# Prompt attention scores from three fp32r passes over rounded parts, with the causal mask added by a matmul

**Trace summary.** One profiled execution on the slowest core, in us unless ns is written; L12 is line 12 of the kernel. 1 busy time (PEld: TensorE's weight loads), 2 busy tenths in 40 slices (PEclk: granted clock), 3 DMA queues, 4 the chain that ended last, 5 costly groups with the idle time before them and its releaser, 6 DMA issues.

```text
span 2551.5 us, 48222 instructions
## 1 busy us (share of the span) xinstructions
PE 2463.4 (97%) x19184; PEld 2394.1 (94%) x19184; DVE 1161.8 (46%) x1782; ACT 866.6 (34%) x1630; POOL 5.0 (0%) x20
## 2 busy tenths in 40 slices
PE   6999999999899999989999999999999999999998
PEld 5999999875899999978999999999999999999998
DVE  4444333555455555535444434444433654444422
ACT  3222223363455555523222223222222223322211
POOL 0000000000000000000000000000000000000000
PEclk9999999999999999989999999999999999999999
DMA  3333333210201111202333233333233332333332
GB/s 108 91 90 90 88 95 107 86 49 27 59 27 48 49 48 42 59 9 75 96 92 91 85 91 90 98 90 90 85 91 90 92 92 70 90 91 93 90 91 71
DMA packets 371956, 198.76 MB, mean 78 GB/s; under 512 B 31088, under 2 KB 368966, under 8 KB 371832
## 3 DMA queue, kind: packets, MB, share of 16 engines
q1 hardware_dynamic: 371812, 197.04, 26.7%
q10 hardware_dynamic: 20, 0.04, 0.0%
HBM read 194.20 MB, written 2.87 MB: 77 GB/s over the span
## 4 chain that ended last, share of the span: by engine, by line
PE 93%; DVE 3%; ACT 2%; issue 2%; DMA 0%; POOL 0%; ACTq 0%; DVEq 0%; POOLq 0%; SPq 0%
PE ps L380 24%; PE ps L382 23%; PE ps L384 23%; PE ps L1273 15%; PE ps L1203 1%; PE ps L1106 1%; PE ps L1215 1%; PE ps L1206 1%; PE ps L1131 1%; ACT sq L1545 1%; PE ps L1130 0%; DVE mxp L1175 0%; PE ps L855 0%; PE ps L856 0%; PE ps L857 0%
## 5 line engine op out<-in xcount | busy, mean ns | idle before, releaser
L369 DVE TENSOR_TENSOR w_lo<-raw,w_hi 128x1024 fp32r<-128x1024 f32 (+2 forms) x328 | 391.7, 1194 | 909.4 <-ACT w_hi L363 909.1
L380 PE MATMUL ps<-h_hi,w_hi 128*128 128x260 f32 x3392 | 690.0, 285 | 15.2 <-DVE h_lo L403 7.4
L384 PE MATMUL ps<-h_hi,w_lo 128*128 128x260 f32 x3392 | 687.3, 284 | 0.0
L382 PE MATMUL ps<-h_lo,w_hi 128*128 128x260 f32 x3392 | 686.4, 284 | 0.0
L363 ACT CAST w_hi<-raw 128x1024 fp32r<-128x1024 f32 (+2 forms) x328 | 336.2, 1025 | 784.4 <-PE ps L384 771.1
L380 PEld LDWEIGHTS ps<-h_hi,w_hi 128*128 128x128 f32 x3392 | 527.8, 190 | 18.0 <-issue 12.1
L384 PEld LDWEIGHTS ps<-h_hi,w_lo 128*128 128x128 f32 x3392 | 527.0, 190 | 0.0
L382 PEld LDWEIGHTS ps<-h_lo,w_hi 128*128 128x128 f32 x3392 | 525.7, 190 | 0.0
L380 PE MATMUL ps<-g_hi,w_hi 128*128 128x260 f32 x1408 | 284.2, 283 | 0.0
L382 PE MATMUL ps<-g_lo,w_hi 128*128 128x260 f32 x1408 | 283.0, 282 | 0.0
L384 PE MATMUL ps<-g_hi,w_lo 128*128 128x260 f32 x1408 | 283.0, 282 | 0.0
(11 more groups left out here) (296 smaller groups left out, 2042.3 us busy)
## 6 DMA issues: line engine op xcount, KB each, us to landing
raw<-in_w_ffn_gate SPq DMA_DIRECT2D x88, 512.0 KB, 3.8
raw<-in_w_ffn_up SPq DMA_DIRECT2D x88, 512.0 KB, 3.8
raw<-in_w_ffn_down SPq DMA_DIRECT2D x64, 512.0 KB, 3.9
cache<-in_cache_latent SPq DMA_DIRECT2D x128, 128.0 KB, 2.0
raw<-in_w_ffn_down SPq DMA_DIRECT2D x32, 384.0 KB, 3.3
raw<-in_w_conv_in SPq DMA_DIRECT2D x24, 512.0 KB, 3.7
raw<-in_w_o_attn SPq DMA_DIRECT2D x8, 512.0 KB, 4.0
cache<-in_cache_krope SPq DMA_DIRECT2D x128, 32.0 KB, 1.8
```

The lines of the kernel that those rows point to most:

```text
L369: nc.vector.tensor_tensor(w_lo[:, un.half, 0:n], src, w_hi[:, un.half, 0:n], ALU.subtract).then_inc(unit_lo_made, 1)
L380: nc.tensor.matmul(o[b], hi, mh[:, x0 + b * HALF:x0 + (b + 1) * HALF], start=start, stop=False)
L382: nc.tensor.matmul(o[b], hi, ml[:, x0 + b * HALF:x0 + (b + 1) * HALF], start=False, stop=False)
L384: mm = nc.tensor.matmul(o[b], lo, mh[:, x0 + b * HALF:x0 + (b + 1) * HALF], start=False, stop=stop)
```

**Timings so far.**

| | us |
|---|---|
| median of 3 runs (lowest to highest) | 2557.19 (2556.73 to 2558.88) |
| the profiled execution: its own time | 2553.28 |
| its span in the trace | 2551.5 |
| TensorE busy / VectorE busy / ScalarE busy, of the span | 2463.4 (97%) / 1161.8 (46%) / 866.6 (34%) |
| prompt attention: first score matmul (released by the last copy of the transposed keys, `k_r`, on ScalarE) | at 554.66 |
| prompt attention: last values product of the last head | at 641.41, for 3.80 |

**Computes.**

```python
SEQ, N_HEADS, QK_NOPE_DIM, QK_ROPE_DIM, V_HEAD_DIM, Q_BLOCK = 512, 8, 128, 64, 128, 128
    def attend_block(args):
        qb, blk = args
        sc = jnp.einsum('bqhd,bkhd->bhqk', qb, k).astype(jnp.float32) * ATTN_SCALE
        qpos = blk * Q_BLOCK + jnp.arange(Q_BLOCK, dtype=jnp.int32)
        sc = jnp.where(kpos[None, :] <= qpos[:, None], sc, -jnp.inf)
        p = jax.nn.softmax(sc, axis=-1).astype(v.dtype)
        return jnp.einsum('bhqk,bkhd->bqhd', p, v)
...
    return jnp.einsum('bshv,hvd->bsd', o, w_o), lat, kr
```

**Modification.** The queries and keys of a head are split into an fp32r part and a rest just ahead of the head: two casts on ScalarE and two subtractions on VectorE of 128 x 512 each, and twice as many for an even head, since the rotary parts are split for two heads together. A score tile is then six fp32r matmuls (three of 128 rows, three of 64) and a seventh, of 128 columns, that adds the mask as identity times mask; VectorE's addition of the mask goes away. The parts of the heads lie in `w_hi` and `w_lo`, so the first two units of the output projection, which were split ahead of the prompt attention, are now split inside the decode attention, and their loads are issued after the prompt attention.

```diff
--- before.py
+++ after.py
@@ -111,6 +111,8 @@
 
         ps = ctx.enter_context(nc.psum_tensor("ps", [P, 8, 512], F32))
         xT = sb("xT", [P, KD * T])
+        with ExitStack() as z:
+            rope_hl = sb("rope_hl", [P, RAW, UC], F32R, z)
         raw = sb("raw", [P, RAW, UC])
         w_hi = sb("w_hi", [P, 2, UC], F32R)
         w_lo = sb("w_lo", [P, 2, UC], F32R)
@@ -122,6 +124,9 @@
         inv = sb("inv", [P, T])
         causal = sb("causal", [P, P])
         own = sb("own", [DEC, DEC, H])
+        with ExitStack() as z:
+            ident_r = sb("ident_r", [P, P], F32R, z)
+            causal_r = sb("causal_r", [P, P], F32R, z)
         cosr = sb("cosr", [P, NT, RH])
         sinr = sb("sinr", [P, NT, RH])
         kr = inv[:, HD:HD + NT * ROPE].rearrange("p (t c) -> p t c", t=NT)
@@ -309,6 +314,7 @@
         qsb_made, qsT_made, qrp_made, qr_folded, qrT_made = (
             sem("qsb_made"), sem("qsT_made"), sem("qrp_made"), sem("qr_folded"), sem("qrT_made"))
         rows_made, k_copied = sem("rows_made"), sem("k_copied")
+        split_hi_made, split_done, masks_made = sem("split_hi_made"), sem("split_done"), sem("masks_made")
         os_hi_made, os_lo_made = (
             sem("os_hi_made"), sem("os_lo_made"))
 
@@ -839,10 +845,10 @@
                                  ).then_inc(cache_in[s][p // 4], 16)
 
             wo = a["w_o_attn"].rearrange("h v d -> (h v) d")
-            add_sp(sp, u0 + WO, wo, 0)
             sp.wait_ge(s_new_read, 1)
             sequence(0, 0)
             sp.wait_ge(attn_left, 1)
+            add_sp(sp, u0 + WO, wo, 0)
             sequence(1, 1)
             sp.dma_start(wuv_raw[:], wuv_src).then_inc(wuv_in, 16)
             with sp.Fori(1, DEC // 2) as it:
@@ -1119,23 +1125,72 @@
                 mm.then_inc(p_turned, 1)
 
             pe.wait_ge(job_read, J_END)
+            pe.wait_ge(masks_made, 2)
             for s in range(QT * H + 3):
                 if s < QT * H:
                     h, i = s // QT, s % QT
-                    c0 = DEC + i * P
-                    r = ROPE * (h % 2)
+                    qh, ql, kh, kl = head_parts(h)
+                    qrh, qrl, krh, krl = rope_parts(h)
+                    c = slice(i * P, (i + 1) * P)
                     nk = (i + 1) * P
+                    if i == 0:
+                        pe.wait_ge(split_done, h + 1)
                     if s >= 4:
                         pe.wait_ge(exp_made, s - 3)
-                    nc.tensor.matmul(ps[:, i, 0:nk], q_n[:, h, c0:c0 + P], k_n[:, h, 0:nk], start=True, stop=False)
-                    nc.tensor.matmul(ps[:, i, 0:nk], q_r[r:r + ROPE, h // 2, c0:c0 + P], k_r[r:r + ROPE, h // 2, 0:nk],
-                                     start=False, stop=True).then_inc(scores_made, 1)
+                    o = ps[:, i, 0:nk]
+                    nc.tensor.matmul(o, qh[:, c], kh[:, 0:nk], start=True, stop=False)
+                    nc.tensor.matmul(o, qh[:, c], kl[:, 0:nk], start=False, stop=False)
+                    nc.tensor.matmul(o, ql[:, c], kh[:, 0:nk], start=False, stop=False)
+                    nc.tensor.matmul(ps[:, i, i * P:nk], ident_r[:], causal_r[:], start=False, stop=False)
+                    nc.tensor.matmul(o, qrh[:, c], krh[:, 0:nk], start=False, stop=False)
+                    nc.tensor.matmul(o, qrh[:, c], krl[:, 0:nk], start=False, stop=False)
+                    nc.tensor.matmul(o, qrl[:, c], krh[:, 0:nk], start=False, stop=True).then_inc(scores_made, 1)
                 if s >= 6 and (s - 6) % 4 == 0:
                     values((s - 6) // 4)
                 if 2 <= s < QT * H + 2:
                     turn(s - 2)
 
-        def prompt_act(act):
+        def head_parts(h):
+            return (w_hi[:, h % 2, 0:SEQ], w_lo[:, h % 2, 0:SEQ], w_hi[:, h % 2, SEQ:], w_lo[:, h % 2, SEQ:])
+
+        def pair_parts(p):
+            q, k = rope_hl[:, p % 2, :], rope_hl[:, 2 + p % 2, :]
+            return q[:, 0:SEQ], q[:, SEQ:], k[:, 0:SEQ], k[:, SEQ:]
+
+        def rope_parts(h):
+            r = ROPE * (h % 2)
+            return [w[r:r + ROPE] for w in pair_parts(h // 2)]
+
+        def head_split_act(act, h):
+
+            qh, _, kh, _ = head_parts(h)
+            if h >= 2:
+                act.wait_ge(scores_made, QT * (h - 1))
+            nc.scalar.copy(qh, q_n[:, h, DEC:]).then_inc(split_hi_made, 1)
+            nc.scalar.copy(kh, k_n[:, h, :]).then_inc(split_hi_made, 1)
+            if h % 2 == 0:
+                qrh, _, krh, _ = pair_parts(h // 2)
+                nc.scalar.copy(qrh, q_r[:, h // 2, DEC:]).then_inc(split_hi_made, 1)
+                nc.scalar.copy(krh, k_r[:, h // 2, :]).then_inc(split_hi_made, 1)
+
+        def head_split_dve(dve, h):
+
+            qh, ql, kh, kl = head_parts(h)
+            dve.wait_ge(split_hi_made, 6 * (h // 2) + (4 if h % 2 == 0 else 6))
+            nc.vector.tensor_tensor(ql, q_n[:, h, DEC:], qh, ALU.subtract)
+            ins = nc.vector.tensor_tensor(kl, k_n[:, h, :], kh, ALU.subtract)
+            if h % 2 == 0:
+                qrh, qrl, krh, krl = pair_parts(h // 2)
+                nc.vector.tensor_tensor(qrl, q_r[:, h // 2, DEC:], qrh, ALU.subtract)
+                ins = nc.vector.tensor_tensor(krl, k_r[:, h // 2, :], krh, ALU.subtract)
+            ins.then_inc(split_done, 1)
+
+        def prompt_act(act, u0):
+            nc.scalar.copy(ident_r[:], ident[:]).then_inc(masks_made, 1)
+            nc.scalar.copy(causal_r[:], causal[:]).then_inc(masks_made, 1)
+            act.wait_ge(unit_used, u0 + WO)
+            act.wait_ge(job_read, J_END)
+            head_split_act(act, 0)
             for s in range(QT * H + 3):
                 if s < QT * H:
                     h, i = s // QT, s % QT
@@ -1145,6 +1200,8 @@
                         act.wait_ge(p_turned, s - 1)
                     nc.scalar.activation(pn[:, s % 2, 0:nk], ps[:, i, 0:nk], ACT.Exp, bias=nb[:, s:s + 1],
                                          scale=qs[:, i, h:h + 1], accum_out=sums[:, s:s + 1]).then_inc(exp_made, 1)
+                    if i == 0 and h + 1 < H:
+                        head_split_act(act, h + 1)
                 if 2 <= s < QT * H + 2:
                     e = s - 2
                     act.wait_ge(p_turned, e + 1)
@@ -1166,12 +1223,12 @@
             nc.vector.tensor_tensor(hv_lo[:, h, DEC:], ps[:, 6 + h % 2, :], hv_hi[:, h, DEC:], ALU.subtract).then_inc(o_lo_made, 1)
 
         def prompt_dve(dve, step):
+            head_split_dve(dve, 0)
             for s in range(QT * H + 1):
                 if s < QT * H:
                     h, i = s // QT, s % QT
                     nk = (i + 1) * P
                     dve.wait_ge(scores_made, s + 1)
-                    step.link(nc.vector.tensor_tensor(ps[:, i, i * P:nk], ps[:, i, i * P:nk], causal[:], ALU.add))
                     step.link(nc.vector.tensor_reduce(mxp[:, s:s + 1], ps[:, i, 0:nk], AX.X, ALU.max))
                     nc.vector.scalar_tensor_tensor(out=nb[:, s:s + 1], in0=mxp[:, s:s + 1], scalar=-1.0,
                                                    in1=qs[:, i, h:h + 1], op0=ALU.mult, op1=ALU.mult).then_inc(neg_made, 1)
@@ -1182,6 +1239,8 @@
                     step.link(nc.vector.reciprocal(rs[:, e:e + 1], sums[:, e:e + 1]))
                     nc.vector.tensor_scalar(pn[:, e % 2, 0:nk], pn[:, e % 2, 0:nk], rs[:, e:e + 1], None,
                                             ALU.mult).then_inc(pn_made, 1)
+                if s % QT == 1 and s // QT + 1 < H:
+                    head_split_dve(dve, s // QT + 1)
                 if s >= 8 and s % 4 == 0:
                     head_lo(dve, s // 4 - 2)
             head_lo(dve, H - 1)
@@ -1295,7 +1354,7 @@
                                           start=(c == 0), stop=(c == KC - 1))
             mm.then_inc(os_made, 1)
 
-        def decode_act(act):
+        def decode_act(act, hi):
             def latT(t, g):
                 act.wait_ge(t_made, g + 1)
                 if not (isinstance(g, int) and g < 2):
@@ -1346,6 +1405,8 @@
                             kr_hi(1 - s, 0, it + s)
                         if not (first and s == 0):
                             softmax_part(1 - s, 2 * it + s, t)
+                        if first and s == 1 and t in (4, 9):
+                            hi(t // 5)
                         squares(t, g, (PAGES + 1) * s + t + (t >= PAGES // 2))
 
             kr_hi(0, 0, 0)
@@ -1368,7 +1429,7 @@
                 pool.wait_ge(mx_made, count)
                 nc.gpsimd.partition_all_reduce(mxa[:], mx8[:], P, bass.bass_isa.ReduceOp.max).then_inc(mxa_made, 1)
 
-        def decode_dve(dve, step):
+        def decode_dve(dve, step, unit_lo):
             step.link(nc.vector.memset(sc[:, :, PAGES, :], NEG))
             step.link(nc.vector.memset(pr[:], 0.0))
             nc.vector.memset(cache1[:, :, ONE:ONE + 2], 1.0).then_inc(cache_ones[1], 1)
@@ -1454,6 +1515,8 @@
                             softmax_part(1 - s, b, t, g, 3 * (((PAGES + 1) * s + PAGES // 2) % 2))
```

(12 more changed lines are left out.)

**Forecast.** It took a loop through TensorE, VectorE and ScalarE, 10.3 us a head, as the bound, no engine being full. First split 5.2, tiles -1.4, heads about 0, decode 0.5 and clock 1.5 summed to +5.8 us: 2563 us, range 2552 to 2576.

**After the run.** The kernel needs nearly the same time, 0.20% more.

| | before | changed |
|---|---|---|
| median of 20 runs each, us (lowest to highest) | 2557.61 (2551.33 to 2560.82) | 2562.58 (2559.26 to 2565.69) |
| ratio, with its 95% interval | | 1.0020 (1.0013 to 1.0027) |
| span of the profiled execution, us | 2551.5 | 2557.5 |
| mean granted clock of the profiled execution | 0.986 | 0.983 |

The changed kernel is slower by 0.2%, 5.0 us. The timeline of the changed kernel shows the exposed first split: the last copy of the keys, the casts and subtractions of head 0 (one of four shown of each), and the first score.

The account below looks back on a forecast made before the run.

Parts of the forecast that it names:

- The first split delays the first score by 5.2 us: Before the first score: two mask casts (0.5), four casts (2.1) and four subtractions (2.4), hidden by nothing, delay it about 5.2 us.
- The mask casts: Two casts of the mask ahead of the first score, counted at 0.5 us of the first split's delay.
- The loop over the heads comes out at about 0: Prompt attention: four heads gain 0.3 us each, three lose 0.7 each, the last, without a split, gains about 1.2.
- Taking the mask off VectorE: Score loop: the mask was 0.31 us, of which 0.1 per head counts, as ScalarE takes over as the limit.
- The first four tiles win back 1.4 us: Start of the prompt attention: the four first tiles win back 1.4 us after the first split's delay.
- A lower clock costs 1.5 us: TensorE idles a little more, priced at 1.5 us of lower clock; it fell to 0.59 once already.
- The moved weight splits cost 0.5 us in the decode loop: Decode loop: the two weight splits moved into it may cost 0.5 us there.
- The other side, a gain to 2551 us if the later dip of the clock stays away: The dip from 625 us on, about 4.5 us, stays away and casts hide better: 2551 us; faster given 0.20.

**Why the prediction was right in its time and wrong in some of its terms.**

The main cause of the measured 5.0 us (ratio 1.0020) is the first split, which nothing hides, in two ways: as a wait of 5.1 us in front of the first score, and through TensorE's clock, which fell to 0.50 in that wait and stayed there through the first head. With that wait filled by five matmuls whose result is thrown away, all else as changed, the traced first head ran at 1.00, the mean clock was 0.985 or more in 12 of 12 executions (unfilled: 0.983 or less in 20 of 20), and the kernel took 1.0002 of the time of before. With a wait of nearly the same length (4.97 us) put into the kernel before, and nothing else, it took 1.0028 of it, and 10 of 12 executions were at 0.983 or less, where the kernel before had 10 of 23.

Step by step:

- **The first split delays the first score by 5.2 us: right.** Two mask casts, four casts and four subtractions took 5.1 us from the end of the last key copy to the first score (less than 0.1 before). Half of the 1024-wide casts and subtractions of the weight splits was the right price: the casts start 0.52 us apart and the subtractions 0.60. The mask casts, counted at 0.5 us, were mostly hidden behind the key copy.
- **The loop over the heads comes out at about 0: right in mechanism, sizes off by up to 0.2 us a head.** ScalarE's casts between the first and the second exponential set a head's length. With two casts a head went from 10.30 to 9.78 us (0.3 less was forecast), with four to 10.81 (0.7 more), without a split to 9.31 (1.2 less, a figure that was not worked out). The first two splits of the loop fall ahead of the first values product; behind it three heads with two casts, two with four and one without make -1.5 us, where the forecast's prices make -0.7. Taking the mask off VectorE is worth 0.25 to 0.28 us in a head with casts, where 0.1 was counted: with the mask put back there, heads with two and four casts took 10.03 and 11.09 us.
- **The first four tiles win back 1.4 us: wrong, and put without a reason.** The time from the first score to the first values product went from 11.7 to 18.0 us, since the clock was at 0.50. At full clock, with the wait filled, it was 11.9 us: nothing was won back even then, as casts and subtractions of the next heads' splits are already on the chain of the first head.
- **A lower clock costs 1.5 us: mis-sized, at about half.** In the traces the first head alone lost 6.1 us to the clock (18.0 us against 11.9 with the wait filled). In the medians it counts for less, since many executions of before have a low clock too. Between executions of the same low-clock kind the changed kernel is only 1.6 to 2.1 us slower than before; the other 3 us of the 5.0 go with losing the better kind (before: 25 of 52 at 0.985 or more, with a median of about 2553 us; changed: none of 20). One profile of before, of the better kind, did not show that these executions are only a part; that its own time was 2553.3 us and the median 2557.2 was the hint.
- **The moved weight splits cost 0.5 us in the decode loop: not seen.** The span of its key matmuls was 458.1 us before (650.8 to 1108.9) and 456.8 after (657.5 to 1114.3). In the three traced kernels that split these weights ahead of the loop it was 457.7 to 459.0 us, in the five that split them inside it 456.8 to 457.7.
- **The other side, a gain to 2551 us if the later dip of the clock stays away, did not come.** The dip of before cost about 4.5 us in its trace, as forecast (23.55 us from the sixth values product to the last, 617.86 to 641.41, where one head of 10.30 us and a last stretch of 8.79 us make 19.1 at full clock). The profiled execution of the changed kernel has only a shorter one (0.66 from 619.4 to 624.4 us), and the first head's low clock is there in its place.

So the time, 2563 us forecast and 2562.6 measured, was hit partly by luck, by terms that cancel: the first tiles were priced 1.6 us too well and the clock at half of its 3 us, while the loop gained more than forecast and the decode loop lost nothing. At equal clock the parts from the last key copy to the last values product are 5.1 us of wait, 0.2 up to the first values product, -1.5 for the six heads behind it and -0.6 for the last stretch, from the last but one values product to the last (8.79 us with the wait added to the kernel before, 8.19 in the changed kernel). Their sum, 3.2 us, stands beside 1.6 to 2.1 us between executions of the low-clock kind, and 2.7 us between the kernel with the wait filled and the better kind of before. The rest is not accounted for, and executions of one kind scatter by more than that.

What stays open is what picks the kind of execution. Ahead of the scores stand ten microseconds of narrow matmuls (8, 64 and 128 columns). Four kernels had a short dip of the clock inside that stretch in their traces, before any score, and then went different ways: with the wait filled the clock was at 1.00 through the first head, with the mask matmul alone or the wait alone in the kernel before it fell again, and with head 0 in float32 and one thrown-away matmul it held until TensorE stalled for 2.84 us. Without any split ahead of the first score and with an idle time of only 0.87 us in its place, the clock was low in the profiled execution and 11 of 12 executions were at 0.984 or less, though the profiled one itself was at 0.985; with only the mask matmul added to the kernel before, and 0.60 us of idle time, 9 of 10 were at 0.983 or less. The long wait goes with a low clock nearly always, and filling it makes that go; it is not the only thing that brings it on. The kernel without a split ahead of the first score took 1.0007 of the time of before (0.9996 to 1.0018, which overlaps the 1.0013 to 1.0027 of the changed kernel): taking the wait away seems to win back a part, even where the low clock stays. The Trainium skill, page "TensorE: Matmul & The Clock Gate", section "What's actually happening", says that the activity monitor runs freely beside the kernel, so that the point of change differs between runs; the two kinds of execution of one unchanged kernel, 7 to 8 us apart, agree with that, and no run here shows the monitor itself.

**What to carry to other kernels.**

Splitting operands just ahead of their use has to be priced at its first instance, which has nothing to hide behind; the repeats cost only what exceeds the idle time of the engine that does them. If TensorE has to wait there anyway, price the clock of what follows as well, and try thrown-away matmuls in the wait: here they were worth 3 to 5 us. When the times of one kernel fall into two groups, compare the mean clock of many executions before reading a difference of 0.2% into an edit, and do not take one profile for the median: the mask matmul alone shortened each head by 0.48 us and its median was still higher.

**What was not expected of the hardware.**

The low clock outlasted the wait: in the changed kernel, with TensorE busy 9.96 of 10 us and then 11.80 of 11.80, the granted clock stayed at 0.50 for some 20 us. And an unchanged kernel on one core has two kinds of execution, 0.986 with about 2553 us and 0.982 with about 2561 us, in about equal numbers. A long idle time is not needed: with 0.87 us in front of the first score the clock was at 0.50 for the first head all the same.
